# Both ends of a two-layer decoder step: x loaded in pieces from ScalarE's queue, the first norm behind the second weight unit, and the embedding gate and last norm on other engines

## The chip, the cores and the metric

The kernel runs on one core of one Trainium2 chip. The metric is device microseconds (us) of one execution of the whole program, which is one inference step of a two-layer decoder for a prompt of 256 tokens and 8 sample tokens (264 columns).

## The reference

```python
def layer(...):
    mix, buf_new, S_new = mixer(rmsnorm(h, norm1[i]), buf, S, pos0, w_in[i], w_pool[i], pool_scale[i], w_o[i])
    h = h + mix
    hn = rmsnorm(h, norm2[i])
    f = swiglu(hn, ...) if i % 2 == 0 else moe(hn, ...)
    h = h + f
    gate = sigmoid(h @ w_ple_gate[i])
    e = p_l @ w_ple[i]
    return h + gate * e, buf_new, S_new

y = rmsnorm(h, final_norm)
```

`rmsnorm(x, g)` is `x * rsqrt(mean(x*x) + 1e-6) * g`. D_MODEL is 1024, held as 8 chunks of 128 rows (one per partition) by 264 columns. `mixer` starts with one product by `w_in` (1024 x 2560), a feed-forward part (dense in layer 0, experts in layer 1) follows, and each layer ends with the gated embedding `gate * e`.

## The kernel before

All activations lie transposed in SBUF: `h` is 128 partitions x 8 chunks x 264 columns of fp32. Every large weight matrix is cut into units, usually 128 x 2048 fp32 (1 MB, eight chunks of rows by 256 output columns). A unit passes through four steps, two units ahead of use: SP loads it into one of four `raw` buffers (L598); ScalarE rounds it to `whi` (`hi`, L1060); VectorE subtracts to `wlo` (`lo`, L1268); TensorE multiplies, three matmuls for each product (L673 to L675: `whi` by `xh`, `whi` by `xl`, `wlo` by `xh`), 48 matmuls of 264 columns for a unit that gives two output chunks. The activation is split the same way: ScalarE makes `xh` (or `mh`) from `h` (`part`, L1070), VectorE the rest `xl` (or `ml`) (`finish`, L1280 and L1284). All five engines run orders written out by hand, with semaphores between them.

The results of units alternate over four PSUM banks, so two units fill them: the first matmul of the third unit waits until VectorE has taken the first chunk out (`acc_free`). What VectorE does at that place (`z_chunk`, L1424) is to multiply the chunk by `rstd`, the inverse root of the norm. So the norm of `h` is not needed before a unit's matmuls, but before its first result is taken out. Its chain is: ScalarE squares each chunk of `h` (`square`, L1076) into one of two `sq` slots; POOL adds them into `ssum` (`add_square`, L1713 and L1716); TensorE multiplies `ssum` by a matrix of 1/1024 (`side_step` with the name `norm1`, L740); ScalarE takes the root (`norm`, L1099, which needs another activation table than the one loaded); VectorE takes the reciprocal (L1321). The list `AFTER` says behind which unit of `w_in` TensorE does which small step: `norm1` stands in its first entry, behind the first unit, in both layers.

At the start SP issues, in this order: the first unit of `w_in`, the gains, `x` in two halves, a small part of the constants, the second unit, the rest of the constants. Everything is waited for with one semaphore `x_in`.

The embedding stage at a layer's end is one unit of `w_ple` (its results copied to `esb`) and four units of `w_ple_gate`. For each of eight chunks ScalarE takes the sigmoid (`sgp`, L1247), POOL multiplies it into `esb` (L1812), VectorE adds that to `h` (`add_h`, L1440), and ScalarE squares `h` for the next norm. POOL adds the squares between its multiplications.

At the end the norm runs as above, VectorE scales the eight chunks (L1694) and SP stores them in four pieces (L665).

Of the kernel before, what the change touches and what calls it, by code (L numbers as in the profile page):

```python
# [25 lines left out]
F32 = mybir.dt.float32  # L26
# [176 lines left out]
def chunk_table():  # L203
# [11 lines left out]
    for l in range(DEPTH):  # L215
# [7 lines left out]
        for j in range(4):  # L223
# [14 lines left out]

AFTER = [["norm1"], [], [f"rq{c}" for c in range(RC)], [], [f"rk{c}" for c in range(RC)],
         ["kt0", "kt1", "sc00", "sc01"],  # L240
# [126 lines left out]
def program(nc, t):  # L367

    with ExitStack() as ctx:
# [124 lines left out]

        x_in, first_in, const_in, layer_in = sem("x_in"), sem("first_in"), sem("const_in"), sem("layer_in")
        pool_kept, state_out, y_out = sem("pool_kept"), sem("state_out"), sem("y_out")
# [27 lines left out]
        o_used, o_silu, o_done, o_scaled = sem("o_used"), sem("o_silu"), sem("o_done"), sem("o_scaled")  # L524

        dve_step, pool_step = sem("dve_step"), sem("pool_step")

# [17 lines left out]
        def h_final(eng, stage, m):  # L545

            if stage == 0:
                eng.wait_ge(x_in, 48)
            else:
                if stage == 5:  # L550
                    eng.wait_ge(tmp_free, TMP_TAIL + 2 + m)
                    return
                first = {1: A_WO[0], 2: A_PLE[0] - DC, 3: A_PLE[0] + DC, 4: A_WO[1],
                         6: A_PLE[1] + DC}[stage]
                eng.wait_ge(acc_free, first + m + 1)
# [36 lines left out]
        def _(sp):  # L592
# [7 lines left out]
            def dense(layer, first, specs):  # L600
                for j, (name, k0, n, c0, w) in enumerate(specs):
                    u = first + j
                    m = t[name][layer]
                    load(u % RAW, u - RAW + 1 if u >= RAW else None, m[k0 * P:(k0 + n) * P, c0:c0 + w], n, w)

            def feed_forward():

# [16 lines left out]

            dense(0, U_MIX[0], W_IN[:1])
            sp.dma_start(gains[:, :, :], t["gains"]).then_inc(x_in, 16)
            sp.dma_start(h[:, 0:4, :], t["x"][:, 0:4, :]).then_inc(x_in, 16)
            sp.dma_start(h[:, 4:8, :], t["x"][:, 4:8, :]).then_inc(x_in, 16)
            sp.dma_start(const[:, 0:FIRST_CONST], t["const"][:, 0:FIRST_CONST]).then_inc(first_in, 16)
# [33 lines left out]
            for j in range(4):  # L663
                sp.wait_ge(y_ready, 2 * j + 2)
                sp.dma_start(t["y"][:, 2 * j:2 * j + 2, :], h[:, 2 * j:2 * j + 2, :]).then_inc(y_out, 16)  # L665
# [4 lines left out]
        def _(pe):  # L670
# [22 lines left out]
            def unit_pair(u, n, xhi, xlo, row_ready=None):  # L693

                pe.wait_ge(lo_ready, u + 1)
                chunk(n, n, u, DC, 256, 0, xhi, xlo, row_ready).then_inc(acc_full, 1)
                chunk(n + 1, n + 1, u, DC, 256, 1, xhi, xlo).then_inc(unit_used, 1)

            def feed_forward():
# [31 lines left out]
            def side_step(l, name):  # L731
# [4 lines left out]
                if name in ("norm1", "norm2"):  # L736

                    pe.wait_ge(first_in, 16)
                    pe.wait_ge(ss_added, SQUARES_AT[NORM_STAGE[l, name]] + DC)
                    mm = pe.matmul(b[:, 0:T], mean, ssum[:, :], start=True, stop=True)  # L740
                elif name[:2] in ("rq", "rk"):
# [242 lines left out]
            for l in range(DEPTH):  # L984
                for j in range(10):
                    unit_pair(U_MIX[l] + j, A_MIX[l] + 2 * j, xh, xl, (part_lo, PARTS_AT[3 * l]) if j == 0 else None)
                    for name in AFTER[j]:
                        side_step(l, name)
# [65 lines left out]
        def _(act):  # L1054
# [196 lines left out]


        @block.vector
        def _(dve):
# [344 lines left out]

            lo(0, cols[0])  # L1600
            for m in range(DC):
                finish(0, m)
            lo(1, cols[1])
            for l in range(DEPTH):
# [94 lines left out]
        def _(pool):  # L1699
# [31 lines left out]
            for l in range(DEPTH):  # L1731
# [74 lines left out]
                if l == 0:  # L1806
                    pool.wait_ge(side_free, SIDE[0, "norm2"] + 1)
                    feed_forward()
                for m in range(DC):
                    pool.wait_ge(acc_free, A_PLE[l] + m + 1)  # L1810
                    pool.wait_ge(gate_ready, DC * l + m + 1)
                    pool.tensor_tensor(esb[l][:, m, :], esb[l][:, m, :], sgp[:, m % 2, :], ALU.mult).then_inc(ge_ready, 1)  # L1812
                    if m % 2 and m > 1:
                        add_square(6 if l else 3, m - 3)
                        add_square(6 if l else 3, m - 2)
                add_square(6 if l else 3, DC - 2)
                add_square(6 if l else 3, DC - 1)
            pool.wait_ge(pool_kept, 32)
# [43 lines left out]
```

## Time and profile before

| what | value |
|---|---|
| median of 3 runs | 1023.94 us (1023.47 to 1024.28) |
| profiled execution, first to last instruction | 1022.8 us |
| TensorE busy | 967.5 us, 95% |
| VectorE busy | 722.5 us, 71% |
| ScalarE busy | 514.5 us, 50% |
| POOL busy | 138.4 us, 14% |
| mean granted TensorE clock | 0.962 of full |

The profile gives the span of its execution and no time around it; the median of the runs is 1.1 us above that span. TensorE works nearly throughout, so a change elsewhere moves the time only where TensorE waits or where its clock changes, and in the stretches before its first and behind its last matmul.

### The profile page before, as it was taken

The numbers are of one execution on the slowest core, as the hardware profiler recorded it, in microseconds if no ns is written. First come the engines' busy times: TensorE is split into PE (matmuls) and PEld (weight loads), VectorE is DVE, ScalarE is ACT, GpSimd is POOL, SyncE is SP. The second block draws the span as 40 slices with busy tenths as digits, with TensorE's granted clock in tenths as the row PEclk, the third lists the DMA queues.
The fourth block names the chain that finished last, engine by engine and source line by source line (L and its number), as shares of the span: only waits on it lengthen the run. The fifth ranks groups of instructions, "written<-read, shape, count | busy, mean of one in ns | idle before, by whom it ended". The sixth has DMA issues, their size and how long they took to land.

```text
span 1022.8 us, 15663 instructions
## 1 busy us (share of the span) xinstructions
PE 967.5 (95%) x6183; PEld 875.3 (86%) x6183; DVE 722.5 (71%) x804; ACT 514.5 (50%) x506; POOL 138.4 (14%) x172
## 2 busy tenths in 40 slices
PE   4999999999999989999899999999999999999974
PEld 4999899999999989988678788787878797888864
DVE  4785576555655778755458896988788896989853
ACT  5321455343444553224346765767476755666542
POOL 4226121101100353341000000000000000000013
PEclk9999899999999999989679999999999999999977
DMA  9934155486358466433058996999789996999801
GB/s 324 321 123 124 41 177 166 140 247 203 120 153 269 148 199 197 143 98 92 33 180 293 363 318 209 334 342 318 278 283 329 347 313 208 339 338 340 289 2 43
DMA packets 153020, 224.58 MB, mean 220 GB/s; under 512 B 5378, under 2 KB 105858, under 8 KB 152816
## 3 DMA queue, kind: packets, MB, share of 16 engines
q1 hardware_dynamic: 150944, 216.64, 63.4%
q0 software_dynamic: 2016, 7.09, 2.2%
q8 instruction: 43, 0.70, 0.3%
q14 instruction: 17, 0.14, 0.0%
HBM read 220.18 MB, written 3.99 MB: 219 GB/s over the span
## 4 chain that ended last, share of the span: by engine, by line
PE 83%; DVE 6%; ACT 5%; DMA 2%; issue 2%; POOL 2%; SPq 0%; DVEq 0%; ACTq 0%; POOLq 0%
PE bank L673 12%; PE bank L674 12%; PE bank L675 12%; PE bank L898 8%; PE bank L899 7%; PE bank L900 7%; PE bank L916 3%; PE bank L917 3%; PE bank L918 3%; ACT whi L1060 3%; DVE wlo L1268 3%; PE bank L876 3%; PE bank L877 1%; PE bank L931 1%; POOL ssum L1716 1%
## 5 line engine op out<-in xcount | busy, mean ns | idle before, releaser
L1268 DVE TENSOR_TENSOR wlo<-raw,whi 128x2048 fp32r<-128x2048 f32 (+3 forms) x222 | 471.9, 2141 | 108.6 <-ACT whi L1060 108.3
L1060 ACT ACTIVATE whi<-raw 128x2048 fp32r<-128x2048 f32 (+3 forms) x222 | 383.9, 1761 | 103.6 <-PE bank L675 64.1
L673 PE MATMUL bank<-xh,whi 128*128 128x264 f32 x672 | 195.9, 292 | 13.8 <-DVE xl L1280 13.8
L674 PE MATMUL bank<-xl,whi 128*128 128x264 f32 x672 | 193.0, 287 | 0.0
L675 PE MATMUL bank<-xh,wlo 128*128 128x264 f32 x672 | 192.8, 287 | 0.0
L898 PE MATMUL bank<-whi,xeh 128*128 128x512 f32 (+1 forms) x384 | 148.6, 387 | 7.0 <-DVE wlo L1268 5.4
L900 PE MATMUL bank<-whi,xel 128*128 128x512 f32 (+1 forms) x384 | 144.7, 377 | 0.0
L899 PE MATMUL bank<-wlo,xeh 128*128 128x512 f32 (+1 forms) x384 | 144.7, 377 | 0.0
L673 PEld LDWEIGHTS bank<-xh,whi 128*128 128x128 f32 x672 | 129.4, 193 | 15.4 <-DVE wlo L1268 10.7
L674 PEld LDWEIGHTS bank<-xl,whi 128*128 128x128 f32 x672 | 129.4, 192 | 0.2
L675 PEld LDWEIGHTS bank<-xh,wlo 128*128 128x128 f32 x672 | 128.6, 191 | 0.0
L1812 POOL TENSOR_TENSOR esb<-esb,sgp 128x264 f32<-128x264 f32 x16 | 17.8, 1125 | 558.0 <-ACT sgp L1247 558.0
L898 PEld LDWEIGHTS bank<-whi,xeh 128*128 128x128 f32 x384 | 72.8, 190 | 21.1 <-DVE wlo L1268 9.1
L900 PEld LDWEIGHTS bank<-whi,xel 128*128 128x128 f32 x384 | 72.6, 189 | 11.3
L673 PE MATMUL bank<-mh,whi 128*128 128x264 f32 x256 | 76.2, 298 | 6.2 <-DVE ml L1284 5.2
L899 PEld LDWEIGHTS bank<-wlo,xeh 128*128 128x128 f32 x384 | 72.8, 189 | 9.7
L675 PE MATMUL bank<-mh,wlo 128*128 128x264 f32 x256 | 74.7, 292 | 1.4 <-issue 1.4
L674 PE MATMUL bank<-ml,whi 128*128 128x264 f32 x256 | 75.0, 293 | 0.0
L916 PE MATMUL bank<-whi,hh 128*128 128x512 f32 x176 | 70.1, 398 | 1.3 <-DVE hl L1554 1.3
L917 PE MATMUL bank<-wlo,hh 128*128 128x512 f32 x176 | 69.2, 393 | 0.0
L918 PE MATMUL bank<-whi,hl 128*128 128x512 f32 x176 | 69.1, 392 | 0.0
L673 PEld LDWEIGHTS bank<-mh,whi 128*128 128x128 f32 x256 | 50.6, 198 | 10.8 <-issue 8.9
(224 smaller groups left out, 1426.0 us busy)
## 6 DMA issues: line engine op xcount, KB each, us to landing
raw<-in_moe_w_down SPq DMA_DIRECT2D x40, 1024.0 KB, 5.3
raw<-in_moe_w_gate SPq DMA_DIRECT2D x32, 1024.0 KB, 5.6
raw<-in_moe_w_up SPq DMA_DIRECT2D x32, 1024.0 KB, 6.3
raw<-in_w_in SPq DMA_DIRECT2D x20, 1024.0 KB, 9.2
raw<-in_moe_w_gate SPq DMA_DIRECT2D x16, 768.0 KB, 4.6
raw<-in_moe_w_up SPq DMA_DIRECT2D x16, 768.0 KB, 4.6
raw<-in_ffn_w_down SPq DMA_DIRECT2D x16, 704.0 KB, 4.7
raw<-in_ffn_w_gate SPq DMA_DIRECT2D x10, 1024.0 KB, 6.1
```

The costliest lines, as they stand in the source:

```text
L673: pe.matmul(out, w_hi, x_hi, start=start, stop=False)
L674: pe.matmul(out, w_hi, x_lo, start=False, stop=False)
L675: return pe.matmul(out, w_lo, x_hi, start=False, stop=stop)
L876: pe.matmul(out, xth[0:w, j, f:f + P], sel, start=(j == 0), stop=False)
L898: pe.matmul(b, X, H[:, kc, :], start=(k0 + kc == 0), stop=False)
L899: pe.matmul(b, X, L[:, kc, :], start=False, stop=False)
L900: mm = pe.matmul(b, Y, H[:, kc, :], start=False, stop=(k0 + kc == DC - 1))
L916: pe.matmul(b, X, H[:, i2, lo_:hi_], start=(f == 0), stop=False)
L917: pe.matmul(b, X, L[:, i2, lo_:hi_], start=False, stop=False)
L918: mm = pe.matmul(b, Y, H[:, i2, lo_:hi_], start=False, stop=(f == FE // P - 1))
L1060: act.activation(whi[off % SPL][:, 0:n], raw[off % RAW][:, 0:n], ACT.Copy).then_inc(hi_ready, 1)
L1268: dve.tensor_tensor(wlo[off % SPL][:, 0:n], raw[off % RAW][:, 0:n], whi[off % SPL][:, 0:n].bitcast(F32), ALU.subtract).then_inc(lo_ready, 1)
```

## The change

The diff, cut to its core:

```diff
-AFTER = [["norm1"], [], [f"rq{c}" for c in range(RC)], [], [f"rk{c}" for c in range(RC)],
+AFTER = [[], ["norm1"], [f"rq{c}" for c in range(RC)], [], [f"rk{c}" for c in range(RC)],
...
             if stage == 0:
-                eng.wait_ge(x_in, 48)
+                eng.wait_ge(gains_in, 16)
+                eng.wait_ge(x_in[m // 2], 16)
...
-            dense(0, U_MIX[0], W_IN[:1])
-            sp.dma_start(gains[:, :, :], t["gains"]).then_inc(x_in, 16)
-            sp.dma_start(h[:, 0:4, :], t["x"][:, 0:4, :]).then_inc(x_in, 16)
-            sp.dma_start(h[:, 4:8, :], t["x"][:, 4:8, :]).then_inc(x_in, 16)
+            first_rows(0, top_in)
+            first_rows(1, raw_landed[0])
...
             for j in range(4):
-                sp.wait_ge(y_ready, 2 * j + 2)
+                if j < 3:
+                    sp.wait_ge(y_ready, 2 * j + 2)
+                else:
+                    sp.wait_ge(y_pool, 2)
...
+            def first_pair():
+
+                pe.wait_ge(top_lo, 1)
+                H = whi[0][:, :].rearrange("p (k w) -> p k w", k=DC)
+                L = wlo[0][:, :].rearrange("p (k w) -> p k w", k=DC)
+                for k in range(DC):
+                    if k == DC // 2:
+                        pe.wait_ge(lo_ready, 1)
+                    pe.wait_ge(part_lo, k + 1)
+                    for m in range(2):
+                        mm = weights_first(bank[m][:, 0:T], ...)
...
+                    if l == DEPTH:
+
+                        pe.wait_ge(ss_added, SQUARES_AT[6] + DC - 2)
+                        pe.matmul(b[:, 0:T], mean, ssum[:, :], start=True, stop=False)
+                        for m in (DC - 2, DC - 1):
+                            pe.wait_ge(sq_ready, SQUARES_AT[6] + m + 1)
+                            mm = pe.matmul(b[:, 0:T], mean, sq[:, m % 2, :], start=False, stop=(m == DC - 1))
...
-            hi(0, cols[0])
-            h_final(act, 0, 0)
+            act.dma_start(gains[:, :, :], t["gains"]).then_inc(gains_in, 16)
+            for i in range(4):
+                act.dma_start(h[:, 2 * i:2 * i + 2, :], t["x"][:, 2 * i:2 * i + 2, :]).then_inc(x_in[i], 16)
+            act.wait_ge(top_in, 16)
+            act.activation(whi[0][:, 0:UNIT // 2], raw[0][:, 0:UNIT // 2], ACT.Copy).then_inc(top_hi, 1)
             for m in range(DC):
+                h_final(act, 0, m)
                 part(0, m)
+                if m == 1:
+                    act.wait_ge(raw_landed[0], 16)
+                    act.activation(whi[0][:, UNIT // 2:], raw[0][:, UNIT // 2:], ACT.Copy).then_inc(hi_ready, 1)
...
+                    if l and j == 3:
+                        act.activation(rstd[0:1, 0:1], rstd[0:1, 0:1], ACT.Sqrt)
                     finish_pair(6 if l else 3, 2 * j)
...
+            for m in range(DC - 2, DC):
+                act.activation(hg[:, m, :], h[:, m, :], ACT.Copy, scale=gains[:, 4, m:m + 1]).then_inc(hg_ready, 1)
             norm(DEPTH, "norm1")
...
                     for m in (2 * j, 2 * j + 1):
+                        dve.wait_ge(gate_ready, DC * l + m + 1)
+                        dve.tensor_tensor(esb[l][:, m, :], esb[l][:, m, :], sgp[:, m % 2, :], ALU.mult).then_inc(ge_ready, 1)
                         dve.wait_ge(ge_ready, DC * l + m + 1)
                         add_h(None, m, esb[l][:, m, :])
...
-            for m in range(DC):
+            for m in range(DC - 2):
                 dve.scalar_tensor_tensor(out=h[:, m, :], in0=h[:, m, :], scalar=gains[:, 4, m:m + 1], in1=rstd[:, :],
                                          op0=ALU.mult, op1=ALU.mult).then_inc(y_ready, 1)
...
-                for m in range(DC):
-                    pool.wait_ge(acc_free, A_PLE[l] + m + 1)
-                    pool.wait_ge(gate_ready, DC * l + m + 1)
-                    pool.tensor_tensor(esb[l][:, m, :], esb[l][:, m, :], sgp[:, m % 2, :], ALU.mult).then_inc(ge_ready, 1)
...
+                for m in range(DC - 2 * l):
+                    add_square(6 if l else 3, m)
+            for m in range(DC - 2, DC):
+                pool.wait_ge(hg_ready, DC + m - (DC - 3))
+                pool.wait_ge(side_free, SIDE[DEPTH, "norm1"] + 1)
+                pool.tensor_tensor(h[:, m, :], hg[:, m, :], rstd[:, :], ALU.mult).then_inc(y_pool, 1)
```

In words: SP now loads the first unit as two halves and ScalarE issues the gains and `x` in four pieces. The first unit's conversion is done by halves, and TensorE goes through it chunk of rows by chunk of rows for both outputs (`first_pair`). The step `norm1` stands behind the second unit, in both layers, since `AFTER` serves both. The gate's multiplication goes from POOL to VectorE in both layers. In the last norm, TensorE adds the last two squares itself, ScalarE loads the table of the root ahead of them and multiplies the last two chunks by their gains, and POOL scales these two chunks by `rstd` while VectorE scales six.

TensorE's order, around the second and third units of `w_in` in layer 0 (it reads the same in layer 1), before. `whi_55` is the second unit, `whi_56` the third, L740 the norm's step:

```order
L673 MATMUL bank<-xh,whi_54 128x264
L674 MATMUL bank<-xl,whi_54 128x264
L675 MATMUL bank<-xh,wlo_58 128x264
L740 MATMUL bank<-ssum,const 128x264 [waits ss_added,first_in]
L673 MATMUL bank<-xh,whi_55 128x264 [waits lo_ready]
...
L675 MATMUL bank<-xh,wlo_59 128x264
L673 MATMUL bank<-xh,whi_56 128x264 [waits acc_free,lo_ready]
```

And of the change (L776 is the norm's step):

```order
L688 MATMUL bank<-xh,wlo_58 128x264
L686 MATMUL bank<-xh,whi_55 128x264 [waits lo_ready]
...
L686 MATMUL bank<-xh,whi_55 128x264
L687 MATMUL bank<-xl,whi_55 128x264
L688 MATMUL bank<-xh,wlo_59 128x264
L776 MATMUL bank<-ssum,const 128x264 [waits ss_added,first_in]
L686 MATMUL bank<-xh,whi_56 128x264 [waits acc_free,lo_ready]
```

The second unit's 48 matmuls stood between the norm's step and the wait on `acc_free`; now nothing stands between them.

ScalarE's order at the program's start, of the change (`whi_54` is the first unit, `whi_55` the second). Before, it was one conversion of 128x2048, the eight `xh`, three squares and then `whi_55`:

```order
L1192 DMA gains<-in_gains 128x40
L1194 DMA h<-in_x 128x528 x4
L1196 ACT_TABLE_LOAD
L1196 ACTIVATE whi_54<-raw_50 128x1024 [waits top_in]
L1109 ACTIVATE xh<-h,gains 128x264 [waits x_in0,gains_in] x2
L1202 ACTIVATE whi_54<-raw_50 128x1024 [waits raw_landed0]
L1109 ACTIVATE xh<-h,gains 128x264 [waits x_in1,gains_in] x2
L1109 ACTIVATE xh<-h,gains 128x264 [waits x_in2,gains_in] x2
L1109 ACTIVATE xh<-h,gains 128x264 [waits x_in3,gains_in] x2
L1115 ACTIVATE sq<-h 128x264 x2
L1115 ACTIVATE sq<-h 128x264 [waits ss_added]
L1099 ACTIVATE whi_55<-raw_51 128x2048 [waits raw_landed1]
```

Six of the eight `xh` and all squares stand behind the wait for the first unit's second half, and the second unit's conversion behind them.

ScalarE's order at the program's end, before:

```order
L1247 ACTIVATE sgp<-bank 128x264 [waits ge_ready,acc_full]
L1247 ACTIVATE sgp<-bank 128x264 [waits ge_ready,unit_used]
L1076 ACTIVATE sq<-h 128x264 [waits ss_added,acc_free]
L1076 ACTIVATE sq<-h 128x264 [waits ss_added]
L1099 ACT_TABLE_LOAD [waits side_full]
L1099 ACTIVATE rstd<-bank,const 128x264 [waits first_in]
```

And of the change:

```order
L1293 ACTIVATE sgp<-bank 128x264 [waits ge_ready,unit_used]
L1295 ACT_TABLE_LOAD
L1295 ACTIVATE rstd<-rstd 1x1
L1115 ACTIVATE sq<-h 128x264 [waits ss_added,acc_free]
L1115 ACTIVATE sq<-h 128x264 [waits ss_added]
L1299 ACTIVATE hg<-h,gains 128x264 x2
L1138 ACTIVATE rstd<-bank,const 128x264 [waits side_full,first_in]
```

The table load has moved from behind the norm's matmul to ahead of the last two squares, and two products by the gains stand ahead of the root.

## Rows read from the trace of the kernel before

**Rows 1.** TensorE's longest waits, whole program: total us, times, longest us.

```profile
PE bank L673 <- DVE xl L1280: 13.8, 3, 10.8
PE bank L740 <- POOL ssum L1716: 7.8, 2, 4.8
```

**Rows 2.** Timeline, start: start us, duration us, engine, line, operation, [idle before <-releaser].

```profile
5.97 1.91 ACT L1060 ACTIVATE whi<-raw 128x2048 fp32r<-128x2048 f32 x1 [3.94 <-DMA raw<-in_w_in]
9.39 3.36 ACT L1070 ACTIVATE xh<-h,gains 128x264 fp32r<-128x264 f32 x8 [1.50 <-DMA h<-in_x]
14.06 1.90 ACT L1060 ACTIVATE whi<-raw 128x2048 fp32r<-128x2048 f32 x1
...
16.00 2.29 DVE L1268 TENSOR_TENSOR wlo<-raw,whi 128x2048 fp32r<-128x2048 f32 x1 [2.56 <-ACT whi L1060]
```

**Rows 3.** SP's issue of the second unit; its us to landing; a stage (GB/s last).

```profile
3.31 0.48 SPq L598 DMA_DIRECT2D raw<-in_w_in  x1
...
raw<-in_w_in SPq DMA_DIRECT2D x1, 1024.0 KB, 9.2
...
10.76:16.84 6.08, 6.08 (x28) 6.08 (x29) 3.52 (x8) 5.47 (x11) 2.57 (x4) 1.00 1.07 355
```

**Rows 4.** Timeline of TensorE, layer 0, first to third unit.

```profile
10.76 0.56 PE L673 MATMUL bank<-xh,whi 128*128 128x264 f32 x1 [10.76 <-DVE xl L1280]
...
22.60 0.68 PE L740 MATMUL bank<-ssum,const 128*128 128x264 f32 x2 [3.00 <-POOL ssum L1716]
23.87 0.42 PE L673 MATMUL bank<-xh,whi 128*128 128x264 f32 x1
...
27.17 0.31 PE L673 MATMUL bank<-xh,whi 128*128 128x264 f32 x1
...
30.46 0.28 PE L673 MATMUL bank<-xh,whi 128*128 128x264 f32 x1
```

**Rows 5.** Timeline, layer 0: the norm's chain, from table load to first result.

```profile
23.36 1.28 ACT L1099 ACT_TABLE_LOAD   x1 [0.43 <-PE bank L740]
...
25.18 1.80 DVE L1321 RECIPROCAL rstd<-rstd 128x264 f32<-128x264 f32 x1
27.01 0.77 DVE L1424 TENSOR_TENSOR qk<-bank,rstd 128x264 f32<-128x264 f32 x2
```

**Rows 6.** Timeline at the border of the layers.

```profile
356.04 3.25 POOL L1812 TENSOR_TENSOR esb<-esb,sgp 128x264 f32<-128x264 f32 x2 [2.77 <-ACT sgp L1247]
...
365.80 3.70 ACT L1060 ACTIVATE whi<-raw 128x2048 fp32r<-128x2048 f32 x2
365.67 0.59 PE L673 MATMUL bank<-xh,whi 128*128 128x264 f32 x1 [2.71 <-DVE xl L1280]
...
368.48 0.32 PE L673 MATMUL bank<-xh,whi 128*128 128x264 f32 x1
...
370.71 0.61 PE L740 MATMUL bank<-ssum,const 128*128 128x264 f32 x2
...
376.97 0.28 PE L673 MATMUL bank<-xh,whi 128*128 128x264 f32 x1
```

**Rows 7.** Timeline of TensorE in the last embedding stage: a gap, and the clock after it.

```profile
980.05 0.56 PE L673 MATMUL bank<-mh,whi 128*128 128x264 f32 x1 [5.16 <-DVE ml L1284]
...
986.38 0.28 PE L673 MATMUL bank<-mh,whi 128*128 128x264 f32 x1
```

**Rows 8.** The chain that ended last, from the last sigmoid: start us, us, what.

```profile
1007.25 0.40 ACT sgp L1247
...
1012.01 1.23 PE bank L740 x2
```

**Rows 9.** Timelines of VectorE and SP at the end.

```profile
1008.55 0.95 DVE L1440 TENSOR_TENSOR h<-h,esb 128x264 f32<-128x264 f32 x1 [2.09 <-POOL esb L1812]
...
1016.96 3.32 DVE L1694 SCALAR_TENSOR_TENSOR h<-h,gains,rstd 128x264 f32<-128x264 f32 x8
...
1020.31 0.33 SPq L665 DMA_DIRECT2D out_y<-h  x1
```

More of the change, by code:

```diff
@@ L493, in program @@
         hi_ready, lo_ready, unit_used = sem("hi_ready"), sem("lo_ready"), sem("unit_used")
-        x_in, first_in, const_in, layer_in = sem("x_in"), sem("first_in"), sem("const_in"), sem("layer_in")
+        x_in, gains_in = [sem(f"x_in{i}") for i in range(4)], sem("gains_in")
+        first_in, const_in, layer_in = sem("first_in"), sem("const_in"), sem("layer_in")
+        top_in, top_hi, top_lo = sem("top_in"), sem("top_hi"), sem("top_lo")
         pool_kept, state_out, y_out = sem("pool_kept"), sem("state_out"), sem("y_out")
@@ L524, in program @@
         o_used, o_silu, o_done, o_scaled = sem("o_used"), sem("o_silu"), sem("o_done"), sem("o_scaled")
+        y_pool = sem("y_pool")
         dve_step, pool_step = sem("dve_step"), sem("pool_step")
@@ L604, in dense, with first_rows @@
                     load(u % RAW, u - RAW + 1 if u >= RAW else None, m[k0 * P:(k0 + n) * P, c0:c0 + w], n, w)
+            def first_rows(half, landed):
+                name, _, n, c0, w = W_IN[0]
+                n //= 2
+                dst = raw[0][:, half * n * w:(half + 1) * n * w].rearrange("p (k w) -> p k w", k=n)
+                src = t[name][0][half * n * P:(half + 1) * n * P, c0:c0 + w]
+                sp.dma_start(dst, src.rearrange("(k p) w -> p k w", p=P)).then_inc(landed, 16)
             def feed_forward():
@@ L697, in unit_pair @@
                 chunk(n + 1, n + 1, u, DC, 256, 1, xhi, xlo).then_inc(unit_used, 1)
+            def first_pair():
[7 more added lines that the diff above has]
+                    for m in range(2):
+                        mm = weights_first(bank[m][:, 0:T], H[:, k, m * P:(m + 1) * P], L[:, k, m * P:(m + 1) * P],
+                                           xh[:, k, :], xl[:, k, :], k == 0, k == DC - 1)
+                        if k == DC - 1:
+                            mm.then_inc(unit_used if m else acc_full, 1)
             def feed_forward():
@@ L738, in side_step @@
                     pe.wait_ge(first_in, 16)
-                    pe.wait_ge(ss_added, SQUARES_AT[NORM_STAGE[l, name]] + DC)
-                    mm = pe.matmul(b[:, 0:T], mean, ssum[:, :], start=True, stop=True)
+                    if l == DEPTH:
[4 more added lines that the diff above has]
+                            mm = pe.matmul(b[:, 0:T], mean, sq[:, m % 2, :], start=False, stop=(m == DC - 1))
+                    else:
+                        pe.wait_ge(ss_added, SQUARES_AT[NORM_STAGE[l, name]] + DC)
+                        mm = pe.matmul(b[:, 0:T], mean, ssum[:, :], start=True, stop=True)
                 elif name[:2] in ("rq", "rk"):
@@ L985, in _ @@
                 for j in range(10):
-                    unit_pair(U_MIX[l] + j, A_MIX[l] + 2 * j, xh, xl, (part_lo, PARTS_AT[3 * l]) if j == 0 else None)
+                    if l + j == 0:
+                        first_pair()
+                    else:
+                        unit_pair(U_MIX[l] + j, A_MIX[l] + 2 * j, xh, xl, (part_lo, PARTS_AT[3]) if j == 0 else None)
                     for name in AFTER[j]:
@@ L1598, in over_expert @@
                     dve.tensor_tensor(h[:, m, :], h[:, m, :], osg[:, :], ALU.add).then_inc(o_done, 1)
-            lo(0, cols[0])
+            dve.wait_ge(top_hi, 1)
+            dve.tensor_tensor(wlo[0][:, 0:UNIT // 2], raw[0][:, 0:UNIT // 2],
+                              whi[0][:, 0:UNIT // 2].bitcast(F32), ALU.subtract).then_inc(top_lo, 1)
             for m in range(DC):
                 finish(0, m)
+                if m == 1:
+                    dve.wait_ge(hi_ready, 1)
+                    dve.tensor_tensor(wlo[0][:, UNIT // 2:], raw[0][:, UNIT // 2:],
+                                      whi[0][:, UNIT // 2:].bitcast(F32), ALU.subtract).then_inc(lo_ready, 1)
             lo(1, cols[1])
@@ L1808, in _ @@
                     feed_forward()
-                for m in range(DC):
-                    pool.wait_ge(acc_free, A_PLE[l] + m + 1)
-                    pool.wait_ge(gate_ready, DC * l + m + 1)
-                    pool.tensor_tensor(esb[l][:, m, :], esb[l][:, m, :], sgp[:, m % 2, :], ALU.mult).then_inc(ge_ready, 1)
[L1813 to L1817, printed above, removed]
+                for m in range(DC - 2 * l):
[4 more added lines that the diff above has]
+                pool.tensor_tensor(h[:, m, :], hg[:, m, :], rstd[:, :], ALU.mult).then_inc(y_pool, 1)
             pool.wait_ge(pool_kept, 32)
```

## The prediction, made before the changed kernel ran

> **What bounds the kernel now.** I read the busy times first, then who waited for whom on TensorE, then the timelines at the three places the change touches. TensorE hardly waits; of the waits over the whole program, three for `xl` sum to 13.8 us, 10.8 of it before the first matmul, and two for `ssum` to 7.8 us [rows 1]. So three stretches can move, and I measure each by when TensorE passes a mark: A, the first matmul of layer 0's third unit (30.46, [rows 4]); B, the same in layer 1 (376.97, [rows 6]); C, from the last sigmoid to the end. A unit of 48 matmuls is 5.8 us at 2.4 GHz: from 27.17 to 30.46 there are 27 matmuls, 0.122 us each; from 23.87 to 27.17 there are 15, 0.22 us each, which is 1.2 GHz [rows 4].
>
> **The norm's chain is the price of the move.** From the start of the norm's matmul (22.60, [rows 4]) over table load (1.28), root, reciprocal (1.80) to the end of the first product (27.01 + 0.43, [rows 5]) it takes 4.84 us; the third unit's first matmul needs that product's bank. Before, the second unit covered it in both layers. Now TensorE has nothing between: after a norm matmul of 0.6 us it idles some 4.2 us, twice. What is queued behind it on ScalarE (the fourth unit's conversion) and on VectorE (the same unit's `wlo`) has a whole unit of time left, so those add nothing.
>
> Each such gap also costs clock. After a gap of 3.00 us the trace shows 3.30 us at 1.2 GHz, beginning a little later [rows 4]; after 2.71 us it shows 2.81 us (365.67 to 368.48, [rows 6]); after 5.16 us, 6.33 us (980.05 to 986.38, [rows 7]). Low time loses 0.45 of itself (1 - 0.122 / 0.22), so 1.3, 1.5 and 2.8 us. No gap of 4.2 us is in the trace; it lies between, and I take 2.0 us, with 1.3 and 2.8 as ends.
>
> **A, the start.** Before, the first unit landed by 5.97 and `x` by 9.39; the eight `xh` took 3.36 us, 0.42 each, and the second unit's conversion ran at 14.06, 1.31 us behind the last `xh` [rows 2]. After, ScalarE starts on the first half at 5.97 or somewhat sooner, but the second half now competes with `x`: it lands between 5.97 (if `x` yields) and 9.39 (if both end together). I take 8.6, nearer the end of both together. Its half conversion takes 1.0 us (half of 1.91), six `xh` 2.5: 12.1. The squares and POOL's first copy add the same 1.31: the second unit's conversion at 13.4. Its DMA is no limit: issued at 3.31, 9.2 us to land, 12.5 [rows 3]. `wlo` began 1.94 after `whi` and took 2.29 [rows 2], so it is ready at 17.6. TensorE begins at about 8.5 (half conversion to 7.0, half `wlo` 1.1, one `xl` 0.4), and with 6.3 us at the low clock its 48 matmuls end at 17.2. So not TensorE but `wlo` starts unit two, at 17.65; it ends at 23.45. The squares are in by then (before, 22.6 with a later start). Plus 4.84: the third unit starts at 28.3 instead of 30.46, 2.15 us sooner. The wait for `ssum` of 3.00 and its clock loss are gone within this figure. The new gap's clock takes 2.0 back: A is -0.15. Bounds: conversion at 12.5 gives 3.05 gained, conversion at 14.2 gives 1.35; with the clock's ends A lies in -1.75 to +1.45.
>
> The rows have the DMA engines moving 355 GB/s in this stretch with SP alone issuing data [rows 3]. The Trainium skill (DMA: Bandwidth & Descriptors, "Issuing engines are not separate DMA queues") says that DMAs issued from different engines run on the same 16 engines and interleave. By that, a second issuer saves issue time only, and the landing near 9.39 would be the one to take: A would be +0.65 instead of -0.15.
>
> **B, the border of the layers.** Here the gate's move matters too. Before, POOL needed 3.25 us for two multiplications that overlapped VectorE's `wlo`, and TensorE waited 2.71 us for `xl` [rows 6]. VectorE does such a product in about 0.43 us (the `qk` pair, 0.77, [rows 5]); in its order each chunk is multiplied and added at once behind `wlo`, so I follow it: chunks 4 and 5 done near 358.7, the squares near 359.8, the last sigmoid when TensorE's unit ends (near 361.1), the last `h` 362.05, the last `xl` 363.1. TensorE stood still from 362.96, so the gap vanishes and with it the low clock behind it: unit one ends at 366.5 instead of 370.71. But the second unit's conversion follows the squares: from 363.2, 1.9 us, then `wlo` 2.3, so unit two starts at 367.45, ends at 373.2, and with 4.84 the third unit starts at 378.05, 1.1 us later than 376.97. The new gap's clock adds 2.0: B is +3.1. Lower end +2.4 (clock 1.3). If the gate's move brings nothing here, unit two starts at 370.71, the third at 381.4: +4.4, with the clock +5.7 to +7.2.
>
> **C, the end.** Before: sigmoid from 1007.25, first scaled `h` at 1016.96 [rows 8], eight of them 3.32 us, 0.415 each, last store issued at 1020.31 [rows 9]. After: sigmoid done 1007.64; VectorE multiplies and adds by 1008.6; ScalarE loads the table to 1008.93, a one-element root to 1009.1, squares 6 and 7 to 1009.85 (0.36 between them and 0.42 for the last, as `xh`); TensorE needs about 0.45 for each norm product at the high clock, so the second ends at 1010.95; the two `hg` (0.8) are done by 1010.6 and cost nothing, covered by the matmul; root 0.5, reciprocal 1.8: first scaled `h` at 1013.3, 3.65 sooner. If the clock has fallen, the norm's two matmuls need 1.23 instead of about 0.6 [rows 6, 8], and 0.85 is lost. Then VectorE scales six, 2.5 us, while POOL scales two. VectorE's addition beside a POOL addition took 0.95 instead of 0.43 [rows 9], so two POOL products hold it up by 1.05: 3.55, against 3.32. And the third store is issued then, and the fourth (of POOL's chunks, ready long before) behind it, 0.4 later [rows 9]. So the tail is 0.65 longer. C is -3.0; ends -4.1 (POOL hinders nobody) and -2.1 (clock fallen).
>
> The Trainium skill (SBUF — State Buffer, "Terms") says that VectorE and GpSimd take turns on a shared port pair and the loser blocks for the whole instruction. By that the tail is 2.5 plus two POOL products of 0.75, 4.0 us, and C would be -2.55.
>
> **Sum.** -0.15 + 3.1 - 3.0 = -0.05, on the profiled execution's 1022.8. The 1.1 us between that span and the median I keep: 1023.9.
>
> **The rivals.**
> Forecast, within 0.2% (2.05 us, about what a measurement of this kernel can tell from no change): the three terms cancel. 1023.9. Chance 0.50.
> Slower: VectorE, not POOL, is late at the border. It now holds `wlo`, two multiplications, two additions and two `xl` per unit in one queue; if the last `xl` comes as late as before, the 2.71 us gap stays and the norm's gap comes on top. For it: VectorE's `wlo` took its full 2.29 in that stretch already. Against: it idled there for POOL [rows 6]. B is then +6.4 with the clock at 2.0: 1027.2. It decides once 2.1 us of the 3.3 are missing. Chance 0.24.
> Faster, by the ends: POOL doesn't hinder VectorE in the tail (C -4.1), and the early halves start unit two with the conversion at 12.5 (A -1.05): 1021.9 or, with the clock's low end in both gaps, 1020.5. Against it: the 0.95 us addition [rows 9]. Chance 0.20.
> Faster, by the clock: it doesn't fall in gaps of 4.2 us. 1019.9. All three shorter and longer gaps in the rows were followed by 1.2 GHz. Chance 0.06.
>
> **Range and chances.** The likeliest case alone spans 1021.9 to 1026.0. The range reaches to the slower and faster cases until 2 in 10 are out: 1020.8 to 1027.0. Faster 0.26, same 0.50, slower 0.24.
>
> **What would show it.** In the timeline of TensorE, a gap of about 4.2 us before the third unit in both layers, ended by VectorE's first product with `rstd`, and a low clock behind it; no wait for `ssum` in layer 0; no wait for `xl` at 363. Between the end of the first unit and the second, about 0.5 us at the start and 1.0 us in layer 1, ended by `wlo`. At the end 1013.3 minus 1007.25, so 6.05 us, from sigmoid to first scaled `h`, then 3.55 to the last one. The forecast is wrong if the gaps are hidden by a unit I have not seen, if the clock stays low much longer than 6 us behind one, or if the first `whi` half arrives with `x` and everything behind it slips.

## The result and the profile after

| | changed | before, same chip | ratio, 95% interval |
|---|---|---|---|
| first comparison | 1026.84 us (1024.84 to 1027.35, 7 runs) | 1023.47 us (1023.07 to 1024.53, 7 runs) | 1.0023 (1.0012 to 1.0034) |
| the same pair again, on another chip | 1026.20 us (1025.09 to 1030.97, 12 runs) | 1025.75 us (1022.07 to 1029.04, 24 runs) | 1.0011 (0.9996 to 1.0025) |

The change makes the kernel 0.23% slower, 2.4 us, in the first comparison, and 1.1 us in the second, which includes no change. The forecast was -0.05 us. The ratios are estimated from all runs; the quotients of the medians shown are 1.0033 and 1.0004, which shows how noisy a difference of this size is. The two intervals overlap; weighted by their widths the ratios give 1.0019 (my working). The sum of three terms that nearly cancel missed by 1.1 to 2.5 us.

The profiled execution of the changed kernel has a span of 1023.1 us and took 1024.84, the fastest of its seven. That of before, with 1022.8 us, took about 1024.55 (in the runs of these two kernels the time is 1.74 to 1.87 us above the span), so it stands 1.1 us above its own median. The two traces therefore differ by 0.3 us where the medians differ by more. My 1.1 us between span and median compared one execution with the others.

TensorE's longest waits, changed kernel (total us, times, longest us), to be set against [rows 1]:

```profile
PE bank L686 <- DVE qk L1474: 8.6, 2, 4.3
PE bank L686 <- DVE xl L1330: 8.2, 2, 7.9
...
PE bank L773 <- ACT sq L1115: 1.9, 1, 1.9
...
PE bank L686 <- DVE wlo L1318: 1.7, 3, 0.7
```

The waits for `ssum` (7.8 us) and the one for `xl` at the border are gone; in their place stand two of 4.3 us for `qk`, VectorE's first product with `rstd`.

The start, on ScalarE, against [rows 2] (start us, duration us, engine, line, operation, idle before and what ended it):

```profile
3.48 1.28 ACT L1196 ACT_TABLE_LOAD   x1 [3.48 <-issue]
...
5.07 1.06 ACT L1196 ACTIVATE whi<-raw 128x1024 fp32r<-128x1024 f32 x1 [0.30 <-DMA raw<-in_w_in]
...
8.01 1.06 ACT L1202 ACTIVATE whi<-raw 128x1024 fp32r<-128x1024 f32 x1 [1.07 <-DMA raw<-in_w_in]
8.97 2.53 ACT L1109 ACTIVATE xh<-h,gains 128x264 fp32r<-128x264 f32 x6
```

The second half of the first unit landed at 8.01 (forecast 8.6), the six `xh` ended at 11.50 (forecast 12.1). The early issue on ScalarE also puts its table load behind the DMA issues, without harm: it ends at 4.76, ahead of the first half's landing.

TensorE in layer 0, against [rows 4]: second unit, norm, third unit, and the first matmuls at the high clock again.

```profile
17.25 0.39 PE L686 MATMUL bank<-xh,whi 128*128 128x264 f32 x1 [0.48 <-DVE wlo L1318]
...
23.16 0.61 PE L776 MATMUL bank<-ssum,const 128*128 128x264 f32 x2
28.07 0.56 PE L686 MATMUL bank<-xh,whi 128*128 128x264 f32 x1 [4.31 <-DVE qk L1474]
28.43 0.42 PE L687 MATMUL bank<-xl,whi 128*128 128x264 f32 x1
28.65 0.42 PE L688 MATMUL bank<-xh,wlo 128*128 128x264 f32 x1
...
34.15 0.34 PE L686 MATMUL bank<-xh,whi 128*128 128x264 f32 x1
34.33 0.28 PE L687 MATMUL bank<-xl,whi 128*128 128x264 f32 x1
```

Before, 22.60 was the start of the norm and 30.46 that of the third unit. The unit now starts 2.39 us sooner, but its first 28 matmuls come 0.22 us apart, which is 1.2 GHz, for 6.1 us. The granted clock is the third number from the end of a stretch's row (first the stretch ahead of the first matmul, for later; then the gap, and what follows it; columns: us, busy time of each engine with its instructions, clock, DMA share, GB/s):

```profile
0.00:7.93 7.93, 0.00 (x0) 0.03 (x1) 1.77 (x3) 3.15 (x4) 0.20 (x4) 1.00 0.76 257
...
23.76:28.07 4.31, 0.01 (x1) 0.03 (x1) 2.80 (x4) 4.21 (x4) 3.89 (x10) 0.93 1.10 353
28.07:34.20 6.13, 6.13 (x28) 6.13 (x29) 5.71 (x6) 2.57 (x2) 0.00 (x0) 0.50 1.05 328
```

In the gap nearly the whole clock is still granted; it is the busy stretch behind it that gets half.

The border of the layers, against [rows 6]:

```profile
363.26 0.49 DVE L1330 SCALAR_TENSOR_TENSOR xl<-h,gains,xh 128x264 fp32r<-128x264 f32 x1 [0.18 <-ACT xh L1109]
...
363.76 3.71 ACT L1099 ACTIVATE whi<-raw 128x2048 fp32r<-128x2048 f32 x2
...
368.05 0.39 PE L686 MATMUL bank<-xh,whi 128*128 128x264 f32 x1 [0.70 <-DVE wlo L1318]
...
373.95 0.61 PE L776 MATMUL bank<-ssum,const 128*128 128x264 f32 x2
...
378.87 0.43 PE L686 MATMUL bank<-xh,whi 128*128 128x264 f32 x1 [4.31 <-DVE qk L1474]
...
382.18 0.40 PE L686 MATMUL bank<-xh,whi 128*128 128x264 f32 x1
```

The 2.71 us wait for `xl` is gone, unit two starts 2.9 us sooner (368.05, before 370.96), and the third unit 1.9 us later than before.

The end, against [rows 8, 9]:

```profile
1010.50 0.39 ACT L1293 ACTIVATE sgp<-bank 128x264 f32<-128x264 f32 x1 [2.51 <-PE bank L688]
1010.90 1.28 ACT L1295 ACT_TABLE_LOAD   x1
...
1012.77 1.16 PE L773 MATMUL bank<-sq,const 128*128 128x264 f32 x4 [1.86 <-ACT sq L1115]
...
1016.37 3.48 DVE L1752 SCALAR_TENSOR_TENSOR h<-h,gains,rstd 128x264 f32<-128x264 f32 x6
1016.48 1.87 POOL L1872 TENSOR_TENSOR h<-hg,rstd 128x264 f32<-128x264 f32 x2 [8.21 <-DVE rstd L1371]
1017.78 2.93 SPq L678 DMA_DIRECT2D out_y<-h  x4
```

From the last sigmoid to the first scaled `h` it is 5.87 us now (9.71 before), and from there to the end of the last store's issue 4.34 (1016.37 to 1020.71).

### The profile page after: what moved, and what is told of

It reads as the page before. It is cut to its first block, busy times and chain, and to the rows that moved or that the text cites. A ratio compares the mean times of both kernels' runs of the same rounds, so it can differ in the third digit from the quotient of the medians.

```text
span 1023.1 us, 15670 instructions
## 1 busy us (share of the span) xinstructions
PE 969.5 (95%) x6187; PEld 875.6 (86%) x6187; DVE 724.4 (71%) x819; ACT 515.9 (50%) x510; POOL 120.5 (12%) x156
## 4 chain that ended last, share of the span: by engine, by line
PE 44%; DVE 5%; ACT 3%; issue 1%; DMA 1%; DVEq 0%; ACTq 0%
PE bank L934 8%; PE bank L935 8%; PE bank L936 8%; PE bank L952 3%; PE bank L953 3%; PE bank L954 3%; DVE wlo L1318 3%; PE bank L912 3%; ACT whi L1099 2%; PE bank L913 1%; PE bank L686 1%; PE bank L688 1%; PE bank L687 1%; PE bank L967 1%; PE bank L975 1%
## 5 line engine op out<-in xcount | busy, mean ns | idle before, releaser
L1771 POOL COPY ssum<-sq 128x264 f32<-128x264 f32 x5 | 2.4, 474 | 579.0 <-ACT sq L1115 579.0
```

## The experiments

Times are medians; ratios are against runs of the kernel before on the same chip, with their 95% intervals. 0.0010 of ratio is 1.0 us.

**1. Layer 1's norm back behind the first unit; layer 0's stays behind the second.**

```diff
-                    for name in AFTER[j]:
-                        side_step(l, name)
+                    if j == (1, 0)[l]:
+                        side_step(l, "norm1")
+                    for name in AFTER[j]:
+                        if name != "norm1":
+                            side_step(l, name)
```

> The changed kernel, with the norm's step behind the second unit in layer 0 only and behind the first in layer 1. Theory of the gap: the 4.3 us stall of TensorE in layer 1 and the low clock behind it (3.5 us in the profiled execution, often more) are all that the move costs there. Layer 1's third unit then starts about 5.0 us sooner after its second, and some 1.6 to 2.7 us of clock come back: 1020.3 us, 1019.5 to 1021.0, faster than both kernels. Rival, that the changed kernel's excess over the forecast comes from elsewhere (its tail, or DMA from a second queue): only the clock-free part comes back or less, 1022 or more.

Measured 1018.73 us, 0.9948 (0.9935 to 0.9961): 7.7 us below the changed kernel's ratio. In its trace of the border the norm's step stands ahead of unit two, and no wait for `qk` is left in layer 1:

```profile
368.62 0.61 PE L776 MATMUL bank<-ssum,const 128*128 128x264 f32 x2
369.31 1.28 ACT L1141 ACT_TABLE_LOAD   x1 [0.40 <-PE bank L776]
...
369.48 0.39 PE L686 MATMUL bank<-xh,whi 128*128 128x264 f32 x1 [0.25 <-DVE wlo L1321]
```

Unit two is waiting for `wlo` there anyway, so the norm's matmul and its chain cost almost nothing. All the rest of the change stays and pays: 7.7 us at this one place is more than the 5.3 us that the remainder brings.

**2. The move alone**: the kernel before with the norm behind the second unit in both layers (the same edit with `(1, 1)`, on before).

> The kernel before with nothing changed but the place of the norm's step, behind the second unit in both layers. Gap theory: layer 0 trades its 3.0 us wait for squares for a 4.3 us wait with more low clock behind it, about +2; layer 1 gets 4.4 us of stall and 1.6 to 2.7 of clock: together 1031.5 us, 1030 to 1033. Rival, that TensorE has other work to cover the chain: 1025 or less.

Measured 1033.15 us, 1.0086 (1.0070 to 1.0102): 8.8 us slower. Both waits of 4.31 us are there (third units at 29.90 and 383.35), with 3.0 and 4.5 us of low clock behind them, and the wait for `xl` of 2.71 stays.

**3. Both gaps filled**: the changed kernel with matmuls whose result nobody reads behind each norm step, into a bank that is free.

```diff
                     for name in AFTER[j]:
                         side_step(l, name)
+                        if name == "norm1":
+                            i = SIDE[l, name] + 1
+                            if i >= 4:
+                                pe.wait_ge(side_free, i - 3)
+                            for _ in range(32):
+                                pe.matmul(bank[4 + i % 4][:, 0:T], xh[:, 0, 0:P], xh[:, 0, :], start=True, stop=True)
```

> The changed kernel with 32 matmuls of 264 columns behind each layer's first norm step, into a free bank that nobody reads: 3.9 us of work inside a stall of 4.3 us, so the stall stays and only its idleness goes. If the clock behind the gaps is what was undersized, both third units run at 2.4 GHz from their first matmul: 2.7 and 1.6 us less than in the profiled execution, about 4 us in the median: 1022.5 us, 1021.5 to 1023.5. If the clock costs nothing beyond the forecast's 2.0 each, but the excess is in DMA, tail or time around the span, it gains at most 1 us more or less than that: the rival's number is 1026.8, no change, when the low level has another cause than the idle time.

Measured 1019.79 us, 0.9954 (0.9940 to 0.9968), 7.1 us below the changed kernel's ratio. Layer 0's third unit starts 0.73 us later (28.80), and layer 1's 1.17 us sooner (377.70) only because layer 0's low clock is gone, so the gain is the clock. Of layer 0's third unit:

```profile
28.80:35.00 6.20, 6.20 (x50) 6.17 (x51) 5.73 (x7) 1.16 (x1) 0.00 (x0) 1.00 1.05 291
```

50 matmuls in 6.20 us at the full clock, against 28 in 6.13 above.

**4. The tail without POOL**: the changed kernel, VectorE scales all eight chunks; the two `hg` and POOL's two products are gone.

```diff
-            for m in range(DC - 2):
+            for m in range(DC):
                 dve.scalar_tensor_tensor(out=h[:, m, :], in0=h[:, m, :], scalar=gains[:, 4, m:m + 1], in1=rstd[:, :],
```

> The changed kernel, with all eight chunks of the last norm scaled by VectorE as before: no products on POOL, no two products by the gains on ScalarE. Theory: POOL's two products hold VectorE up and the fourth store queues behind the third. From the first scaled chunk to the last store's issue it took 3.98 us with the split and 3.35 before, so without it 0.6 us come back: 1026.2 us. Rival, the split does save: +0.4 us, 1027.2.

Measured 1025.88 us, 1.0018 (1.0005 to 1.0030). Against the changed kernel's 1.0023 the timing can't tell 0.5 us, but its trace can:

```profile
1018.41 3.33 DVE L1747 SCALAR_TENSOR_TENSOR h<-h,gains,rstd 128x264 f32<-128x264 f32 x8
1019.34 2.76 SPq L675 DMA_DIRECT2D out_y<-h  x4
```

Eight chunks by VectorE alone take 3.33 us, less than six beside POOL (3.48), and the last issue ends 3.69 us behind the first product (1018.41 to 1022.10) instead of 4.34. POOL's help costs 0.65 us.

**5 to 7. Each other part alone, on the kernel before. 8. All of them without the move.**

The gate (POOL only adds squares):

```diff
                     for m in (2 * j, 2 * j + 1):
+                        dve.wait_ge(gate_ready, DC * l + m + 1)
+                        dve.tensor_tensor(esb[l][:, m, :], esb[l][:, m, :], sgp[:, m % 2, :], ALU.mult).then_inc(ge_ready, 1)
```

> The kernel before, with only the gate's multiplication moved from POOL to VectorE, in both layers. My term B says: the wait of 2.71 us for xl at the border of the layers goes, and with it the low clock behind it; unit two of layer 1 starts at 367.5 instead of 370.7 and the third unit 3.3 us sooner. At the end the last product by the gate is 0.43 us on VectorE instead of POOL's 0.9, so the first scaled h comes 0.5 to 1 us sooner: 4 us less than before, 1019.7. If a gap's low clock costs 3.5 us wherever it stands, as the filled gaps suggest, unit two is no better bound (wlo sets it) and the time is the same 1019.7. The rival, that VectorE takes POOL's place as the late one at the border, says within 0.5 us of before or slower.

Measured 1018.96 us, 0.9939 (0.9926 to 0.9951), 6.2 us less, 2.2 more than expected. The old gap's clock (numbers 13 to 15) accounts for some 0.8 of that; the rest is not located. At the border only the step to unit two is left as a wait, and at the end the first scaled `h` comes 8.63 us behind the last sigmoid, not 9.71:

```profile
369.29 0.39 PE L673 MATMUL bank<-xh,whi 128*128 128x264 f32 x1 [0.25 <-DVE wlo L1268]
...
1013.72 3.32 DVE L1696 SCALAR_TENSOR_TENSOR h<-h,gains,rstd 128x264 f32<-128x264 f32 x8
```

The end's diff is that of the change, without the gate. The start's is its parts of SP, ScalarE, VectorE and `first_pair`; number 8 is the changed kernel with `(0, 0)` in the edit of number 1.

> The kernel before, with only the end changed: TensorE adds the last two squares, ScalarE loads the root's table ahead of them and multiplies the last two chunks by their gains, POOL scales these. The gate stays on POOL. My term C says 3.65 us sooner to the first scaled h and 0.65 back in the tail, of which 0.5 to 1 us belongs to the gate on VectorE: 2 to 2.5 us less than before, about 1021.5. If the ends bring nothing outside the profiled execution, within 0.5 us of before.

Measured 1024.17 us, 0.9988 (0.9977 to 0.9999), 1.2 us less, where I had expected 2 to 2.5. From the last sigmoid to the end of the span it is 14.12 us against 15.55. My number was wrong by its own terms: 3.0 less the gate's 1.1 is 1.9, which the interval holds.

> The kernel before, with only the start changed: x in four pieces on ScalarE's queue, the first unit by halves, TensorE going through it by chunks of rows. The norm stays behind the first unit in both layers. TensorE's first unit ends at 16.8, but POOL's sum of squares is ready only at 21.4 (22.5 before), so the wait for ssum grows from 3.0 to 4.6 us: the third unit starts at 29.3 instead of 30.5, 1.1 us sooner. If a longer gap costs more clock (1.3 us lost after 3.0 us idle, 2 to 3.5 after 4.3 to 5 us), 0.7 to 2 us of it go back: between 1 us less and 1 us more than before, 1023.7. If the clock's loss doesn't depend on the gap, 1.1 less.

Measured 1023.99 us, 0.9986 (0.9975 to 0.9997), 1.4 us less; the interval, 0.3 to 2.6 us less, doesn't tell the two cases apart. The wait for `ssum` grew to 5.5 us, more than the 4.6 expected, since TensorE began at 7.66.

> The changed kernel with TensorE's norm behind the first unit in both layers, as before; all else of the change stays. Against the version with only layer 1's norm moved back (1018.7, third unit of layer 0 at 28.6) the wait for ssum of 4.6 us takes the place of the wait for the product by rstd of 4.3 us, and the third unit starts at 29.3: 0.7 us later, so 1019.4. It is also the sum of the gate alone, the end alone and the start alone; if the parts add up, their three differences to before give the same number within 1 us. If the move of layer 0's norm is what costs, 1016 or less.

Measured 1017.87 us, 0.9920 (0.9905 to 0.9934). The three parts sum to 8.9 us less than before; together they bring 8.2. The move on top of them takes the ratio to 1.0023: it costs 10.5 us, of which 7.7 in layer 1 (number 1) and some 2.8 in layer 0.

**9 and 10. One gap filled at a time**, number 9 as number 3 but in layer 1 only, number 10 as number 1 with the filling in layer 0.

> The changed kernel, with 32 matmuls on data that nobody reads behind layer 1's norm step alone: only the gap at the border is filled, layer 0's stays idle. Both filled gave 7.1 us less than the changed kernel. If each gap's low clock costs the same, 3.5 us less than the changed kernel, that is 1.0 us less than before (ratio 0.9990). If my 2.0 us were right per gap, 2 us less: 1.2 more than before. If layer 1's gap is the dearer one, up to 5 us less than the changed kernel: 0.9975.

Measured 1022.70 us, 0.9981 (0.9968 to 0.9993): 4.3 us below the changed kernel's ratio.

> Layer 1's norm back behind the first unit (as in the version that took 0.9948 of before) and the gap of layer 0 filled with 32 matmuls on data that nobody reads. If the idle gap of layer 0 costs 3.5 us of clock, ratio 0.9914; with my 2.0 us, 0.9929; if it costs nothing there, 0.9948.

Measured 1014.97 us, 0.9910 (0.9895 to 0.9925): 3.9 us below number 1. The two can't be told apart: neither layer's gap is the dear one.

**11 and 12. No long gap at all.** The norm's step of layer 0 stands between the second unit's two output chunks; layer 1's behind the first unit.

```diff
+                    elif l == 0 and j == 1:
+                        pe.wait_ge(lo_ready, U_MIX[0] + 2)
+                        chunk(A_MIX[0] + 2, A_MIX[0] + 2, U_MIX[0] + 1, DC, 256, 0, xh, xl).then_inc(acc_full, 1)
+                        side_step(0, "norm1")
+                        chunk(A_MIX[0] + 3, A_MIX[0] + 3, U_MIX[0] + 1, DC, 256, 1, xh, xl).then_inc(unit_used, 1)
```

> Layer 1's norm behind the first unit; in layer 0 the norm's step stands between the two halves of the second unit's matmuls. POOL's sum is ready at 21.4 and the first half ends at 20.2, so TensorE waits 1.2 us there, and about 1 to 1.5 us before the third unit (chain of 4.84 from 21.5 to 26.4, second half until 25.0), which starts at 26.4 instead of 28.6. Two short waits instead of one of 4.3 us. If short waits cost little clock: 2.2 us and most of 3.5 us less than with the norm behind the second unit, ratio 0.990. If every wait costs its clock like the long one, ratio 0.9925.

Measured 1014.99 us, 0.9911 (0.9897 to 0.9924). TensorE there:

```profile
21.22 0.68 PE L776 MATMUL bank<-ssum,const 128*128 128x264 f32 x2 [1.11 <-POOL ssum L1782]
21.54 0.48 PE L686 MATMUL bank<-xh,whi 128*128 128x264 f32 x1
21.86 0.28 PE L687 MATMUL bank<-xl,whi 128*128 128x264 f32 x1
...
26.21 0.36 PE L686 MATMUL bank<-xh,whi 128*128 128x264 f32 x1 [1.40 <-DVE qk L1482]
26.40 0.28 PE L687 MATMUL bank<-xl,whi 128*128 128x264 f32 x1
```

Two waits of 1.11 and 1.40 us, and behind both the matmuls are 0.12 us apart: no low clock. The ratio's interval holds the 0.990 expected for that and just leaves out 0.9925. It is 3.8 us less than number 1, where the norm stands behind the whole unit; from number 8, where it stands at its old place (0.9920), the intervals don't separate it.

> As the last one, with VectorE alone scaling all eight chunks at the end and no products of ScalarE and POOL there. The tail is 3.32 instead of 3.48 us and the last store is issued right behind: 0.6 us less by my term C, 1.1 less by the first measurement of that part, so ratio 0.9890 to 0.9895 if the other is 0.990. If POOL's help in the tail is worth having, more than the other.

Measured 1013.54 us (1012.99 to 1014.92, 4 runs), 0.9892 (0.9875 to 0.9909), with the edit of number 4 added: 11.1 us below the kernel before, and the lowest of all, though its interval overlaps that of number 11.

**13 to 15. What the gaps cost on either side.** Number 13 is the kernel before with its own two gaps filled, 14 the changed kernel again, 15 number 3 again, all on one chip.

```diff
+                    if row_ready is not None and kc == 6 and n == A_MIX[1]:
+                        i = SIDE[1, "norm1"]
+                        pe.wait_ge(side_free, i - 3)
+                        for _ in range(22):
+                            pe.matmul(bank[4 + i % 4][:, 0:T], xhi[:, 0, 0:P], xhi[:, 0, :], start=True, stop=True)
...
+                    if l == 0 and j == 0:
+                        for _ in range(24):
+                            pe.matmul(bank[4 + SIDE[0, "norm1"] % 4][:, 0:T], xh[:, 0, 0:P], xh[:, 0, :], start=True, stop=True)
                     for name in AFTER[j]:
```

> The kernel before, with matmuls on data that nobody reads in its two gaps: 24 ahead of layer 0's norm step (the wait for ssum of 3.0 us) and 22 ahead of the seventh chunk of rows of layer 1's first unit (the wait for xl of 2.7 us). By my terms, 1.3 and 1.5 us of low clock in those gaps, 2.8 us less than before: ratio 0.9973. If gaps cost the same whatever their length, as the filled gaps of the changed kernel did, 7 us less: 0.993. If they cost next to nothing, 1.000. Its span times one minus its mean granted clock, 37 to 39 us before, falls by as much.

Measured 1020.98 us, 0.9958 (0.9944 to 0.9972): 4.3 us, where my terms had 2.8; that lies just outside the interval.

> The changed kernel itself, beside the kernel before on this chip: ratio 1.0023 (1.0012 to 1.0034) again. Its span times one minus its mean granted clock was 38.2 us; if the new gaps' clock is what makes it slower, that is 2 us or more above the same figure of the kernel before; if not, within 1 us of it, and the rest of the difference is time without lost clock.

Measured 1026.20 us, 1.0011 (0.9996 to 1.0025). Its span times one minus its clock is 0.8 us above that of the kernel before, within the 1 us that I had named for the case that the clock is not what makes it slower. The table below shows what that figure leaves out.

> The changed kernel with both gaps filled, beside the changed kernel on the same chip: 7.1 us less than it by the first measurement; 4.4 us if only the 2.2 us seen behind each gap is real, 4.0 by my 2.0.

Measured 1019.84 us, 0.9955 (0.9937 to 0.9973): 5.7 us below number 14.

Every execution comes with its span and its mean granted clock. Span times one minus that clock is the full-speed time that wasn't granted; the mean over all executions on this last chip:

| kernel | executions | not granted, us | the rest of the span, us |
|---|---|---|---|
| before | 24 | 37.2 | 986.5 |
| before, gaps filled | 12 | 33.5 | 985.5 |
| changed | 12 | 38.0 | 986.7 |
| changed, gaps filled | 7 | 32.9 | 985.1 |

The fillings give back 3.7 and 5.1 us of clock. The two kernels themselves differ by 0.8 us in it (standard error 0.6), and by 0.2 in the rest.

The first column also counts the program's end, where TensorE has only the last norm's matmuls left and a low clock costs next to nothing. From the last sigmoid to the end of the span, before and changed:

```profile
1007.25:1022.80 15.55, 1.22 (x2) 0.50 (x2) 6.08 (x10) 3.00 (x5) 3.66 (x5) 0.60 0.18 70
...
1010.50:1023.10 12.60, 1.56 (x6) 0.68 (x4) 6.15 (x9) 3.79 (x8) 1.87 (x2) 0.63 0.22 86
```

That is 6.2 us not granted in the first and 4.7 in the second. The four traces with the old end (before, numbers 2, 7 and 13) have 6.1 to 6.4, mean 6.2; nine with the changed end (changed, numbers 1, 3, 8 to 11, 14 and 15) have 3.9 to 5.5, mean 4.6. So the shorter end hides 1.6 us. Ahead of it the changed kernel lacks 2.4 us of clock more than before (0.8 plus 1.6), and the rest of its span is 1.4 us shorter. I made this correction after seeing the result. Likewise the fillings: with 6.4 at the end of number 13 and 5.3 at that of number 15 (4.5 in 14) they give back some 3.9 and 5.9 us ahead of it, 2.0 and 3.0 for each gap, which fits the times (4.3 and 5.7).

## Why the prediction was wrong, step by step

**The chain and the gaps: right.** Third units waited 4.31 us for the first `qk` (forecast some 4.2), in both layers, and no unseen unit hid them.

**A: right in the mark, off in the clock.** The third unit started at 28.07 (forecast 28.3), unit two at 17.25 (17.65). Its clock cost 2.7 us in this trace (0.45 of 6.1), not 2.0. Until the wait for `wlo` near 337 us the changed kernel is 0.35 us behind, not 0.15 ahead. The Trainium skill (DMA: Bandwidth & Descriptors, "Issuing engines are not separate DMA queues") says that a second issuing engine saves issue time only. The trace agrees: up to 7.93 us the DMA engines moved 257 GB/s, against 265 in the same stretch of the kernel before. The landing at 9.39 and the +0.65 that I derived from it did not come; the second half landed at 8.01. Why 1.4 us sooner is not shown.

**B: right in the sum, partly by luck.** `xl` no longer held TensorE; the third unit came 1.9 us later than before, of which 0.35 are A's, so 1.55 against 1.1. The low clock behind it was 3.5 us, 1.6 lost against 2.0, so B is 3.1 at this place: two errors of 0.4 us that cancel. The rival with VectorE late at the border is refuted, though its 1027.2 lies near the measured time: right number, wrong reason.

**C: right.** 5.87 us to the first scaled `h` (forecast 6.05) and a tail 0.65 us longer (forecast 0.65): from sigmoid to the end of the span 12.60 against 15.55, 2.95 less against 3.0. (The first scaled `h` came 0.2 us sooner than forecast and the last store landed 0.2 us later, which cancel.) The Trainium skill (SBUF — State Buffer, "Terms") has the loser block for the whole instruction, which made the tail's products 4.0 us; here six took 3.48, so POOL's two held VectorE up by 1.0 us and not by the 1.5 of that rule.

**The step that failed is the clock's term, "I take 2.0 us, with 1.3 and 2.8 as ends".** It rested on three gaps, each seen once. Net of what the old gaps had cost (1.5 us behind the one of 3.00 us, 1.3 behind that of 2.71), the term stood in the sum with +1.2 us and everything else with -1.25. On the last chip the clock ahead of the program's end came out at +2.4 us and everything else at -1.4. The filled kernels say the same: 5.9 less 3.9 is 2.0 us by the clocks, and by the times it is 2.1 (6.4, the mean of 7.1 and 5.7, less 4.3). A new gap costs 2.9 to 3.5 us of clock by these, 3.9 and 4.3 by the fillings one at a time (numbers 9 and 10), and not 2.0; an old one costs 2.0 to 2.2 and not 1.3 or 1.5.

The timelines alone don't show it. How long the clock stays low behind the same gap of 4.31 us varies: 6.1 and 3.5 us here, 5.6 in number 1, 3.0 and 4.5 in number 2, some 5.3 each in number 4 (twice) and number 9, 2.8 and 3.3 in number 14. These ten average 4.5 us, so 2.0 lost each, which is what I took. The Trainium skill (TensorE: Matmul & The Clock Gate, "What's actually happening") says that the number of slow matmuls at a kernel's start differs between runs of the same kernel. Behind these gaps it is alike, with 2.8 to 6.1 us. The old gap of 2.71 us was followed by 2.8, 3.4, 6.1 and 3.3 us (before, numbers 2, 6 and 7), 1.8 lost each against 1.3. Why filling a new gap gives back 1 us or more above what its timeline shows is open.

So the term was 0.8 to 1.2 us too small, of the 1.1 to 2.5 that I missed by. In the second comparison that is the whole miss. Of the first comparison's, 1.3 to 1.7 us are not located: the clocks of the kernel before are not known for it. It is no larger than what separates two chips (2.4 and 1.1 us for the same pair of kernels), and than the spread of long stretches of the same code from one trace to the next, some 1 us. A sum of -0.05 built from one execution can't tell no change from 0.2%; that was the weak point behind the failed step.

The rival in which the clock doesn't fall is refuted by every one of these gaps; the one by the ends too, since POOL does hold VectorE up and unit two started at 17.25, where a conversion at 12.5 would have had it at 16.75.

**Which part is to blame was open in the forecast and is now shown.** I netted the moved norm and the moved gate at the border into one B of +3.1. Apart they are -6.2 (with 1.0 of it at the end) and about +8, and the better half was free for the taking: with layer 1's norm left in place, the same change is 5.3 us faster than before (number 1), and with both left in place 8.2 us (number 8).

## What to carry to other kernels

When a change moves a step in a shared table, price it in each place where the table is used, not net of the other edits there: here the list served both layers, and one of them had a wait that covered the norm at its old place. A TensorE gap of 3 to 4 us cost its own length here and then 2 to 4 us of clock, so a small step with a 5 us chain behind it should not stand right ahead of the wait for its result; in the middle of a unit its wait was split into pieces of 1 us. When clocks of whole executions are compared, leave out the stretches in which TensorE has nothing to do. A forecast built from one execution of each kernel should carry the spread of the clock's stretches, some 1 us each here, in its range.

## What was not expected of the hardware

- Idle pieces of 1.11 and 1.40 us left the granted clock at 1.00; gaps of 2.71 us and more were followed by 2.8 to 6.3 us at 1.2 GHz.
- During the gap of 4.31 us the granted clock was still 0.93, behind it 0.50.
- VectorE and POOL scaling together were slower than VectorE alone: 3.48 us for six chunks beside POOL's two, 3.33 us for all eight.
- The table load ahead of the last squares took 1.28 us, and the next instruction on ScalarE began 0.02 us behind it.
